# Inner layer norms kept without weight and bias, with the affine part folded and applied later by GpSimd

### What does this kernel compute?

```python
def layer_norm(x, g, b):
    mu = jnp.mean(xf, axis=-1, keepdims=True)
    var = jnp.mean(jnp.square(xf - mu), axis=-1, keepdims=True)
    return ((xf - mu) * lax.rsqrt(var + LN_EPS) * g + b)

def modulate(x, shift, scale):
    return x * (1.0 + scale) + shift

for l in range(DEPTH):
    sh1, sc1, g1, sh2, sc2, g2 = adaln(c, ada_w[l], ada_b[l])
    o = mixer(modulate(y, sh1, sc1), ...)
    y = layer_norm(ALPHA * y + g1 * o, ln1_g[l], ln1_b[l])
    y = layer_norm(ALPHA * y + g2 * channel_mixer(modulate(y, sh2, sc2), l), ln2_g[l], ln2_b[l])
```

### Which lines change?

The norm becomes one pass `(x - mean) * rstd`. The modulation that follows takes its scale times the norm's weight and its shift plus scale times the norm's bias, formed by GpSimd on the columns of `mod` (`fold`). The residual rows get weight and bias later, in place, by GpSimd (`affine`): in the first dense unit, at the start of layer 1 behind the transposes, and tile by tile in expert items 1 to 5. The norm's rows are loaded later, and a small load `ln_cols` brings the weights and biases as columns.

```diff
@@ SyncE
+            sp.dma_start(ln_cols, ln_cols_in).then_inc(s_ln_cols, 16)
-                sp.dma_start(st_l, state_in[l]).then_inc(s_state_in, 16)
                 for i in range(FEAT_LOADS):
                     load(feat_in[l, i], FIRST_FEAT + i)
+                if l:
+                    sp.wait_ge(g_aff, 2 * TILES * l)
+                sp.dma_start(st_l, state_in[l]).then_inc(s_state_in, 16)
...
-                sp.wait_ge(v_x1, TILES * (l + 1))
-                sp.dma_start(RL[:, 2 * D:4 * D], ln_in[l, 1]).then_inc(s_ln, 16)
                 if l == 1:
+                    sp.wait_ge(v_x1, TILES * (l + 1))
...
                     for u in range(DENSE_UNITS):
+                        if u == 1:
+                            sp.wait_ge(g_aff, TILES)
+                            sp.dma_start(RL[:, 2 * D:4 * D], ln_in[l, 1]).then_inc(s_ln, 16)
...
+                if i == EXPERTS:
+                    sp.wait_ge(g_aff, 3 * TILES)
+                    sp.dma_start(RL[:, 2 * D:4 * D], ln_in[1, 1]).then_inc(s_ln, 16)
@@ ScalarE and VectorE, move_input
+                    if l or second:
+                        v.wait_ge(g_mod, 2 * l + second)
@@ VectorE, layer_norms
-                    v.wait_ge(v_var, NORMS * l + TILES + which)
-
-                    for t in order:
-                        link(v.scalar_tensor_tensor(xt[t], xt[t], mv[:, 2 * t:2 * t + 1], ln_g, ALU.subtract, ALU.mult))
                     v.wait_ge(a_rstd, NORMS * l + TILES + which)
                     for t in order:
-                        v.scalar_tensor_tensor(xt[t], xt[t], rstd[:, t:t + 1], ln_b, ALU.mult, ALU.add).then_inc(done, 1)
+                        v.tensor_scalar(xt[t], xt[t], mv[:, 2 * t:2 * t + 1], rstd[:, t:t + 1], ALU.subtract, ALU.mult).then_inc(done, 1)
@@ GpSimd
+            def fold(site, second):
+                cols = ln_cols[:, 2 * KD * site:2 * KD * (site + 1)].rearrange("p (c k) -> p c k", c=2)
+                at = 6 * KD * second
+                shift, scale = (mod[:, at + 2 * KD * i:at + 2 * KD * (i + 1)].rearrange("p (k c) -> p k c", c=2) for i in range(2))
+                part = lampr[:, 0:2 * KD].rearrange("p (k c) -> p k c", c=2)
+                gains, offsets = (cols[:, i].unsqueeze(2).broadcast_to([P, KD, 2]) for i in range(2))
+                link(pool.tensor_tensor(part, scale, offsets, ALU.mult))
+                link(pool.tensor_tensor(shift, shift, part, ALU.add))
+                pool.tensor_tensor(scale, scale, gains, ALU.mult).then_inc(g_mod, 1)
+
+            def affine(t):
+                link(pool.tensor_tensor(xt[t], xt[t], ln_g, ALU.mult))
+                pool.tensor_tensor(xt[t], xt[t], ln_b, ALU.add).then_inc(g_aff, 1)
...
+                        if 1 <= i <= TILES and p == 6:
+                            pool.wait_ge(s_ln, 32 + 16)
+                            affine(i - 1)
...
+                if l:
+                    pool.wait_ge(a_ada, 4 * ADA_LOADS * l + 4 * ADA_FIRST)
+                    fold(2 * l - 1, 0)
+                    pool.wait_ge(s_ln, 32 * l)
+                    pool.wait_ge(s_tr, 16 * l + KD)
+                    for t in range(TILES):
+                        affine(t)
+                    pool.wait_ge(g_aff, 2 * TILES * l)
...
+                pool.wait_ge(s_ln_cols, 16)
+                pool.wait_ge(a_ada, 4 * ADA_LOADS * (l + 1))
+                pool.wait_ge(v_lam, l + 1)
+                fold(2 * l, 1)
...
                     pool.tensor_tensor(r32(slot[0]), slot[0], high(hi_at(0, RING_W)), ALU.subtract).then_inc(g_lo, 1)
+                    if u == 0:
+                        pool.wait_ge(s_ln, 32 * l + 16)
+                        pool.wait_ge(s_tr, 16 * (l + 1))
+                        for t in range(TILES):
+                            affine(t)
```

More of the change, by code:

```diff
@@ L183, in build @@
 def build(nc, x_in, cond_in, ada_bias_in, const_in, par_in, ln_in, ada_in, feat_in, tokm_in, out_in,
-          unit_in, down_in, moe_gu_in, moe_down_in, zero_in, ctx_na_k, ctx_na_v, ctx_df_k, ctx_df_v, state_in, table_in,
+          unit_in, down_in, moe_gu_in, moe_down_in, zero_in, ctx_na_k, ctx_na_v, ctx_df_k, ctx_df_v, state_in, table_in, ln_cols_in,
           y_prompt, y_sample, new_na_k, new_na_v, new_df_k, new_df_v, new_state):
@@ L229, in build @@
         mod = take(2 * 6 * KD)
-        ada_bias_all = take((DEPTH + 1) * 6 * KD)
+        ada_bias_all = take(DEPTH * 6 * KD)
         ada_bias = take(6 * KD)
@@ L233, in build @@
         misc = take(720)
+        ln_cols = take(6 * KD)
         RL = take(4 * D)
@@ L356, in build @@
         s_ln = sem("ln_in")
+        s_ln_cols = sem("ln_columns_in")
         s_ring = [sem(f"ring_in{i}") for i in range(RING)]
@@ L489, in build @@
         g_tab = sem("pool_bias_masked")
+        g_mod = sem("pool_condition_folded")
+        g_aff = sem("pool_rows_affine")
         def units_before(l):
@@ L1365, in move_input @@
                 def move_input(second, ks):
+                    if l or second:
+                        act.wait_ge(g_mod, 2 * l + second)
                     for k in ks:
@@ L1439, in _ @@
                             act.activation(norms[i], FT[:, 6 + i, :], ACT.Square).then_inc(a_sq, 1)
+                    if n == 1 and l:
+                        act.wait_ge(g_aff, 2 * TILES * l)
                     if n == 7:
@@ L2163, in _ @@
                         v.wait_ge(a_gb, 8 * l + 4)
+                        if l:
+                            v.wait_ge(g_aff, 2 * TILES * l)
                     v.wait_ge(s_o, 20 * l + n + 1)
@@ L2170, in _ @@
                     link(v.bn_stats(st_x[:, at:at + 6], x))
-                v.wait_ge(s_ln, 32 * l + 16)
                 layer_norms(1, v_x1, lambda t: st_x[:, 24 * t:24 * t + 24], range(TILES))
@@ L2224, in _ @@
                     moe_items()
-                v.wait_ge(s_ln, 32 * (l + 1))
                 if l == 0:
+                    v.wait_ge(g_aff, TILES)
                     for n, t in enumerate((4, 0, 1, 2, 3)):
@@ L2252, in last_norm @@
                         v.scalar_tensor_tensor(xt[t], xt[t], rstd[:, t:t + 1], ln_b, ALU.mult, ALU.add).then_inc(v_x2, 1)
+                    v.wait_ge(g_aff, 3 * TILES)
+                    v.wait_ge(s_ln, 32 * (l + 1))
                     combine_rows(0)
@@ L2386 @@
 _PROGRAM_INPUTS = ["x", "cond", "ada_bias", "const", "par", "ln", "ada", "feat", "tokm", "out", "unit", "down", "moe_gu", "moe_down", "zero", "ctx_na_k", "ctx_na_v",
-                   "ctx_df_k", "ctx_df_v", "state", "table"]
+                   "ctx_df_k", "ctx_df_v", "state", "table", "ln_cols"]
 _OUTS = [("y_prompt", (P, D)), ("y_sample", (4 * P, D)), ("new_na_k", (DEPTH, P, W_NA)), ("new_na_v", (DEPTH, P, W_NA)),
@@ L2401, in lay_out @@
     b = ada_b.reshape(L, 6 * KD, P).transpose(2, 0, 1)
-    a["ada_bias"] = np.concatenate([b, b[:, -1:]], 1).reshape(P, -1)
+    a["ada_bias"] = b.reshape(P, -1)
     def rows(v):
@@ L2426, in lay_out, with columns @@
     a["ln"] = np.stack([np.concatenate([rows(ln1_g), rows(ln1_b)], -1), np.concatenate([rows(ln2_g), rows(ln2_b)], -1)], 1)
+    def columns(g, b):
+        return [v.reshape(KD, P).T for v in (g, b)]
+    a["ln_cols"] = np.concatenate(columns(ln1_g[0], ln1_b[0]) + columns(ln2_g[0], ln2_b[0]) + columns(ln1_g[1], ln1_b[1]), -1)
     def pairs(w):
```

### What does the profiler show before the change?

One profiled execution on the slowest core, in us unless ns is written; L12 is line 12 of the kernel. 1 busy time (PEld: TensorE's weight loads), 2 busy tenths in 40 slices (PEclk: granted clock), 3 DMA queues, 4 the chain that ended last, 5 costly groups with the idle time before them and its releaser, 6 DMA issues.

```text
span 3123.6 us, 51528 instructions
## 1 busy us (share of the span) xinstructions
PE 2813.1 (90%) x21524; PEld 2501.3 (80%) x21524; DVE 1793.2 (57%) x2726; ACT 1319.5 (42%) x1934; POOL 319.9 (10%) x315
## 2 busy tenths in 40 slices
PE   6998998997699999979989989986899999999992
PEld 5997786676699899769978867675798999999992
DVE  2244555666622222352545556665688888888886
ACT  2124222444222122131342234432577777777773
POOL 0001221001200000100012210011100000000002
PEclk7999996999899999979999879998899999999996
DMA  5134211000121212232123110003799999999993
GB/s 215 68 123 158 94 73 61 1 1 10 54 74 63 93 68 71 85 143 74 55 98 110 57 60 1 1 14 149 281 365 367 358 370 355 371 351 380 351 371 122
DMA packets 76517, 477.41 MB, mean 153 GB/s; under 512 B 10225, under 2 KB 13809, under 8 KB 26865
## 3 DMA queue, kind: packets, MB, share of 16 engines
q1 hardware_dynamic: 52672, 316.84, 27.2%
q0 software_dynamic: 23616, 157.30, 13.3%
HBM read 455.49 MB, written 27.53 MB: 155 GB/s over the span
## 4 chain that ended last, share of the span: by engine, by line
PE 76%; DVE 10%; ACT 5%; issue 4%; DMA 3%; POOL 1%; SPq 0%; DVEq 0%; ACTq 0%
PE psum L1321 15%; PE psum L1220 10%; PE psum L839 8%; PE psum L1343 8%; PE psum L1250 4%; PE psum L1181 4%; PE psum L865 3%; PE psum L1128 3%; DMA ring<-in_ada 2%; PE psum L984 2%; PE psum L1086 2%; PE psum L999 2%; ACT stage_rounded L1626 2%; PE psum L1012 2%; PE psum L1113 1%
## 5 line engine op out<-in xcount | busy, mean ns | idle before, releaser
L1321 PE MATMUL psum<-stage_rounded 128*128 128x256 f32 x3728 | 572.4, 287 | 11.0 <-DVE stage_rounded L1704 4.3
L1321 PEld LDWEIGHTS psum<-stage_rounded 128*128 128x128 f32 x3728 | 513.8, 192 | 27.9 <-DVE stage_rounded L1704 12.1
L1704 DVE TENSOR_TENSOR ring_rounded<-ring,stage_rounded 128x2048 fp32r<-128x2048 f32 (+1 forms) x145 | 319.3, 2217 | 2.4 <-ACT stage_rounded L1626 2.4
L1704 DVE TENSOR_TENSOR stage_rounded<-stage,stage_rounded 128x2048 fp32r<-128x2048 f32 (+1 forms) x144 | 318.0, 2223 | 0.0
L1626 ACT CAST stage_rounded<-ring 128x2048 fp32r<-128x2048 f32 (+1 forms) x145 | 269.3, 1863 | 45.5 <-PE psum L1343 28.8
L1626 ACT CAST stage_rounded<-stage 128x2048 fp32r<-128x2048 f32 (+1 forms) x144 | 268.5, 1869 | 43.9 <-PE psum L1343 28.4
L1343 PE MATMUL psum<-stage_rounded 128*128 128x512 f32 x940 | 252.0, 394 | 0.1
L1521 ACT ACTIVATE stage<-psum,arena 128x640 f32<-128x640 f32 (+1 forms) x180 | 126.5, 706 | 232.2 <-DVE arena L2045 232.2
L1321 PE MATMUL psum<-ring_rounded,stage_rounded 128*128 128x256 f32 x760 | 215.9, 284 | 0.0
L1343 PEld LDWEIGHTS psum<-stage_rounded 128*128 128x128 f32 x940 | 175.1, 188 | 42.9 <-DVE stage_rounded L1704 3.7
L1128 PEld LDWEIGHTS psum<-stage 128*128 128x128 f32 x1008 | 135.5, 205 | 68.1 <-issue 36.2
(11 more groups left out here) (318 smaller groups left out, 5872.7 us busy)
## 6 DMA issues: line engine op xcount, KB each, us to landing
ring<-in_ada SPq DMA_DIRECT2D x48, 1024.0 KB, 5.1
ring<-in_moe_gu SPq DMA_DIRECT2D x48, 1024.0 KB, 7.4
ring<-in_moe_gu POOLq DMA_DIRECT2D x47, 1024.0 KB, 7.7
stage<-in_moe_gu SPq DMA_DIRECT2D x46, 1024.0 KB, 7.8
stage<-in_moe_gu POOLq DMA_DIRECT2D x46, 1024.0 KB, 7.5
ring<-in_unit SPq DMA_DIRECT2D x22, 1024.0 KB, 4.8
stage<-in_moe_down SPq DMA_DIRECT2D x22, 1024.0 KB, 7.7
stage<-in_moe_down POOLq DMA_DIRECT2D x22, 1024.0 KB, 7.8
```

What stands on the lines that cost most here:

```text
L1321: mm = pe.matmul(bank(h % 2, 0, 2 * P), r32(x[:, cols]), w[:, k, :], start=(k == 0 and m == 0), stop=(k == KD - 1 and m == 2))
L1704: v.tensor_tensor(r32(w), w, high(M_HIGH[q % M_HI][:, 0:n]), ALU.subtract).then_inc(v_mlo, 1)
```

### How long did it take before?

| what | value |
|---|---|
| median of 3 runs | 3126.11 us |
| profiled execution, its span | 3123.6 us |
| PE / DVE / ACT / POOL busy, share of the span | 90% / 57% / 42% / 10% |
| chain that ended last, by engine | PE 76%, DVE 10%, ACT 5%, issue 4%, DMA 3%, POOL 1% |
| first pass of the three norms starts at | 823.25, 1335.61, 2137.72 us |
| second pass of the three norms starts at | 829.85, 1342.22, 2144.33 us |
| dense channel mixer | about 855 to 1318 us |
| expert stage | about 2203 us to near the end |
| DMA in the expert stage | about 360 GB/s |

### Faster or slower?

Run time stayed within half a per cent, up by 0.16%.

The changed kernel takes 3130.72 us (median of 20 runs, 3124.82 to 3134.79), the kernel before 3124.75 us beside it (20 runs). The ratio is 1.0016 with a 95% interval of 1.0010 to 1.0023: slower by 5 to 6 us (the ratio gives 5.0, the medians 5.97), where 3119 us were forecast.

A forecast was written before the change was run, and what follows sets the result against it. Around the first inner norm VectorE was taken as the path, with TensorE's transposes waiting for its last pass. Terms: 3126.1 - 9.4 (two norms) + 0.5 + 0.3 + 2 = about 3119 us, range 3109 to 3130.

The forecast's parts named there:

- the pass that starts as soon as rstd is there: First inner norm: without the first row of passes, the new pass waits for rstd and starts about 2.3 us earlier.
- the cheaper pass: First inner norm: five new tensor_scalar passes take 3.7 us instead of 6.07, a gain of 2.4 us.
- the row that the prediction scaled: SBUF-to-SBUF tensor_scalar row, columns as scalars: 548 ns for 640 elements, scaled to 1024 at most 877 ns.
- the norm between the layers: Ends near 1348.3, but TensorE's transposes start at 1363.12 behind ScalarE's conditioning columns, so it gives nothing.
- In the dense unit and in the projections they have room.: Weight and bias rows, ten GpSimd passes of 2.59 us per norm, have room in these two places.
- The term that the sum put at nothing: GpSimd's weight and bias passes in the projections: said to have room, with no cost in the sum.
- the row from which the prediction took 2.59 us: Profile row giving 2.59 us for each of the ten GpSimd weight and bias passes per norm.
- 2 us for passes in five expert items: Expert stage: 5.2 us of GpSimd passes per item; 2 us for lost VectorE speed, late weight load, moved norm rows.
- The prediction's strongest way to the other side: Expert items: GpSimd's passes stop VectorE or delay weight loads, losing up to 26 us, 3143 us; slower by over 0.5%: 0.05.

### Why was the prediction wrong?

**Main cause.** The kernel became slower since ten of the moved GpSimd passes run beside VectorE's low parts at the start of layer 1, where TensorE waits for each of those. A low part is what is left of a block of the input when its rounded copy is taken off, a pass with two inputs in SBUF; the first projection needs it. As the durations read, the two engines take turns: four low parts took 9.19 us, 2.30 each, in place of 0.76 us each. The stage from the dense part to the end of layer 1's input projections grew by 9.05 us, nearly as much as both norms gained together (10.25 us). With only the start of these passes put behind the last low part, the kernel took 3118.9 us against 3125.39 before the change, and the growth of the stage was gone; with the passes alone added to the old kernel it took 3136.93 us.

**The gain: right.** The prediction had 2.3 us from the pass that starts as soon as rstd is there and 2.4 us from the cheaper pass, 4.7 us at each of two norms. Measured are 4.71 us behind the mixer of layer 0 (4.68 to 4.71 over four traces of the new norm) and 5.54 us before the experts (3.92 to 5.54). The pass took 0.74 us (3.70 for five), 0.73 estimated. That close a hit is in part luck: the row that the prediction scaled gave at most 0.877 us, for a pass with one column as scalar, and 0.73 was not worked out from it; with 0.877 the gain would have come out at 4.0 us a norm. That the norm between the layers gives nothing held too: with all passes cut to two columns the stage behind it took 259.01 us against 259.91.

**The step that failed:** "In the dense unit and in the projections they have room." For the dense unit it held: the dense part took 460.05 us before and 458.95 after. For the projections as a whole it is so: VectorE was busy for 12.15 of the first 28 us before the change. But the passes are released by the last transpose, and at that moment the low parts of the input, one after another, are what TensorE waits for: between its first matmul there (1372.52 us) and the last low part (1378.39) VectorE was busy 5.48 of 5.87 us before the change. GpSimd was priced as an engine off the path; it took the path by holding up the engine on it. The term that the sum put at nothing measured 9.05 us.

The trace before already had a hint. At the end of the dense part five GpSimd passes ran from 1316.32 to 1329.08 us; VectorE's residual passes took 2.53 us and three times 1.45 us beside them, and 1.23 us after. These five are also the row from which the prediction took 2.59 us for a GpSimd pass; undisturbed, the new passes took 2.00.

The Trainium skill states the rule in "SBUF — State Buffer", section "Who interferes with whom": "A DVE instruction with two SBUF inputs contends with a GpSimd instruction that reads SBUF". The traces agree: the low part, with two SBUF inputs, went from 0.76 to 2.30 us, and the move with its data from PSUM stayed at 1.12 us beside the same passes. The sum of the prediction left it out at this place.

**The expert stage: nearly right.** The prediction put in 2 us for passes in five expert items, for lost VectorE speed, a late weight load and a 1 MB load of the norm's rows; measured are 2.67 us, about 0.5 us an item. With the passes cut there the items took their old 253.32 us, and TensorE's waits for VectorE's low parts of the weights fell from 5.1 to 2.6 us: it is the held VectorE. A load issued late by GpSimd is there too, but it cost nothing visible in this trace. With the passes of layer 1 started behind the last low part it did: the five items took 258.39 us, three of them 51.3 us as here, and the two in which ScalarE waited 2.5 and 1.7 us for a weight load 52.52 and 51.98 us. The prediction's strongest way to the other side, that GpSimd's passes stop VectorE, named the right mechanism, but placed it in the expert stage, at up to 26 us. There VectorE has some slack (43.09 of 51 us busy in an item before the change); at the start of layer 1 it had almost none.

**The clock: about 3 us, hidden by a head start.** The last low part was done 62.93 us behind the dense part before the change and 71.20 us after, 8.27 us later. From there to the end of the first 18 output tiles of the projections it took 122.66 us before (837 matmuls) and 123.47 after (822 matmuls, since TensorE had done 15 more while it waited for low parts). At the earlier rate 822 would have taken 120.5 us, so about 3 us, an estimate from these rows, were lost to slower matmuls, at a mean granted clock of 0.98 in place of 1.00 (1.00 is 2.4 GHz), behind a stretch in which TensorE stood idle up to 1.4 us at a time.

**What stays open.** Gains (4.71 + 5.54) and losses (9.05 + 2.67) nearly cancel, to 1.5 us lost, while the spans of the two profiled executions differ by 5.5 us and the medians by 6. Most of the rest, 2.93 us, lies in the mixer of layer 1, which no experiment aimed at: 505.22 us against 502.29 in this pair, and 502.29 to 508.14 over six traces, with no order by what a kernel does. The same 4176 matmuls or so kept TensorE busy for 442.05 us before and 444.77 after there, and for 440.51 to 449.70 over the six, so that most of the spread is the rate at which they ran. The other 1.1 us are the sum of small differences, the largest of them a late expert item of 52.37 us in place of 50.68, in which ScalarE waits 2.7 us for a weight load; of the other traces, only the one with the passes cut in the expert stage has such an item. Whether some of these 4 us belongs to the change was not settled.

### What carries over to other kernels?

Moving work from VectorE to an idle GpSimd is not free while VectorE runs passes with two SBUF inputs: ask which VectorE pass is running when the moved work is released, and whether TensorE is waiting for that pass. Release such work by the end of the critical passes, not by the first moment that its data allow: one changed wait turned a loss (ratio 1.0016) into a gain (ratio 0.9984, 95% interval 0.9972 to 0.9996; medians 3118.9 and 3125.39 us). And where GpSimd also issues loads, work put in front of a load makes it late: 16.9 us into an expert item in place of 12.8.

### What did the hardware show that was not expected?

At the start of layer 1, GpSimd and VectorE alternated pass by pass, as their durations read. A low part of 640 elements then took 2.30 us, about the length of the GpSimd pass in front of it (2.46 to 2.58), and GpSimd's own pass of 1024 elements, 2.00 us when undisturbed, took about 2.5. So short VectorE passes lose the most in proportion: 0.76 to 2.30 us here, while a low part of 2048 elements went from 2.29 us to 3.32 in one run and 4.08 in another. The hold goes both ways: cut to two columns, a GpSimd pass took 0.20 us alone, and 1.58 us when it started 0.03 us after the first of two low parts of VectorE.
